# PEER feed-forward on one core: 432 columns on the dense path for 448, 16 prompt tokens moved to a second gather tile, four weight blocks split ahead of the last sub-key lists

## The diff under test

The dense path keeps 432 of the 448 columns. The 16 tokens 432 to 447 go by a second gather tile: its 128 partitions are 8 ranks x 16 tokens, and rank r has slots 16r to 16r+15, so 16 more gathers serve 16 x 128 pairs (NG = 144). Their h2 rows are transposed (extra_h2) and copied to the other seven ranks by SP (copy_h2); their choices are made second, as tile LAST, and SP moves them into the 8 x 16 form (regroup). The 16 gathers stand in the middle of each table's order (GATHERS). Their sums over the ranks are formed by a matmul with of_ex, 0 and 1, into columns 432 to 447 of the v stage's PSUM (extra_out, eight blocks before the end).

Weight blocks 0 to 3 are split earlier: low(0) and low(1) ahead of list 14, low(2) and low(3) ahead of list 15; choosing starts at step 3 (AHEAD). The comparisons of two groups are one instruction of 1024 elements. Gates are read back in 3 parts for 4. More dots and adds stand in each step. Semaphore counts follow the new order.

```diff
-ND = T - P
-PTILES = [(t * P, min(P, ND - t * P)) for t in range((ND + P - 1) // P)] + [(ND, P)]
+NC = T - P
+EX = 16
+ND = NC - EX
+PTILES = [(t * P, min(P, NC - t * P)) for t in range((NC + P - 1) // P)] + [(NC, P)]
 NPT = len(PTILES)
+LAST = NPT - 2
+EX0 = ND - PTILES[LAST][0]
+RANKS = P // EX
+EXSLOTS = SLOTS // RANKS
+NG = SLOTS + EXSLOTS
...
-PARTS = 4
+PARTS = 3
...
-STAGES = (("choose", NPT - 1), ("choose", 0), ("choose", 1), ("rows", 0), ("choose", 2), ("rows", 1), ("choose", 3),
+STAGES = (("choose", NPT - 1), ("choose", LAST), ("choose", 0), ("choose", 1), ("rows", 0), ("choose", 2), ("rows", 1),
           ("rows", 2), ("rows", 3))
+NTH = {t: n + 1 for n, t in enumerate(t for kind, t in STAGES if kind == "choose")}
...
-_s = 0
+AHEAD = 3
+_s = AHEAD
...
-        for _g in range(0, PTILES[_t][1] // TOK, 2):
+        for _g in range(0, min(PTILES[_t][1], ND - PTILES[_t][0]) // TOK, 2):
...
+FIRST_DOT = AHEAD + CHUNKS + 2
...
-SHORT_CHUNKS = (0, 1, 2, 3, 4, 7, 8, 10)
+SHORT_CHUNKS = (0, 1, 2, 3, 4, 6, 7, 8, 10)
...
     if c in ROWS_AT:
-        return 2 if c % 3 == 0 else 1
+        return 2 if c % 2 == 0 or c % 9 == 0 else 1
     if c < ROUTED:
         return int(any(c - first in SHORT_CHUNKS for first in CHOOSE_AT.values()))
     if c < NB:
-        return 2
-    return 2 if c % 24 == 0 else 1
+        return 3 if c % 2 else 2
+    return 2 if c % 6 == 0 else 1
...
+GATHERS = list(range(SLOTS // 2)) + list(range(SLOTS, NG)) + list(range(SLOTS // 2, SLOTS))
+EX_LAST = SLOTS // 2 + EXSLOTS
+EX_LANDED = 16 * (2 * RANKS - 1)
...
+        pack = at("pack", [P, 2, SLOTS], B, U32)
+        h2_ex = at("h2_ex", [P, D], B + 108288)
+        routed = at("routed", [P, 2, NG], B + 112384, U32)
+        expert, gate_s = routed[:, 0], routed[:, 1].bitcast(F32)
+        act_v = at("act_v", [P, NG], B + 113536)
+        act_g = at("act_g", [P, NG], B + 114112)
+        of_ex = at("of_ex", [P, EX], B + 114688)
+        f_ex = at("f_ex", [P, D], B + 12288)
...
+            def copy_h2():
+
+                sp.wait_ge(s["h2te"], 2)
+                for r in range(1, RANKS):
+                    sp.dma_start(h2_ex[r * EX:(r + 1) * EX], h2_ex[0:EX]).then_inc(s_ex, 16)
+
+            def regroup():
+
+                sp.wait_ge(s["chose"], NTH[LAST])
+                for r in range(RANKS):
+                    sp.dma_start(routed[r * EX:(r + 1) * EX, :, SLOTS:NG],
+                                 pack[EX0:EX0 + EX, :, r * EXSLOTS:(r + 1) * EXSLOTS]).then_inc(s_ex, 16)
+
             for c in range(2 * NB + 8):
                 if c < 2 * NB:
                     load_block(c)
                 if 0 <= c - 7 < NB:
                     store_early(c - 7)
+                if c == CHUNKS // 2:
+                    copy_h2()
+                if c == CHOOSE_AT[LAST] + CHUNKS + 6:
+                    regroup()
                 g = ROWS_AT.get(c - 8)
                 if g is not None and (g + 2) % GROUPS == 0:
...
-                if 1 <= k < NB // IBLK and (c - NB + 4) % 2 == 0:
+                if 1 <= k < NB // IBLK and (c - NB + 4) % 2 == 0 and part < PARTS:
                     load_gates(k, part)
...
-            for n in range(2 * SLOTS):
+            for n in range(2 * NG):
                 wait(pool, s["gd"], n - GB + 1)
-                table, k = (a["peer_u"], n) if n < SLOTS else (a["peer_v"], n - SLOTS)
+                table, k = a["peer_u"] if n < NG else a["peer_v"], GATHERS[n % NG]
+                if n == SLOTS // 2:
+                    pool.wait_ge(s_ex, EX_LANDED)
...
+            def extra_h2():
+
+                pe.wait_ge(s["top1"], HP - 1)
+                for k in range(KD):
+                    ins = nc.tensor.transpose(ps[0:EX, 3 + 2 * (k // 4), (k % 4) * P:(k % 4 + 1) * P], h2T[:, k, ND:NC], ident)
+                ins.then_inc(s["h2t"], 1)
...
                 u_block(b)
+                if b == 1:
+                    extra_h2()
...
+            def extra_out():
+
+                pe.wait_ge(s["gd"], NG + EX_LAST)
+                for d in range(KD):
+                    mm(ps[:, (d + 3) % 8, ND:NC], f_ex[:, d * P:(d + 1) * P], of_ex[:], False, False)
+
             for b in range(NB):
+                if b == NB - 8:
+                    extra_out()
                 v_block(b)
...
-                   then=lambda: high(0))
+                   then=lambda: (high(0), high(1)))
+
+            def extra_h2():
+                act.wait_ge(s["h2t"], 2)
+                f(h2_ex[0:EX].rearrange("p (b n) -> p b n", b=2), ps[0:EX, 3:6:2, :]).then_inc(s["h2te"], 1)
...
                     early_activation(c - 1)
+                if c == 2:
+                    extra_h2()
...
             for b in range(HP):
-                sub_tops(b)
                 if b == HP - 2:
                     low(0)
-            low(1)
+                    low(1)
+                elif b == HP - 1:
+                    low(2)
+                    low(3)
+                sub_tops(b)
...
-                if t == NPT - 1:
+                if t >= LAST:
                     step(v.scalar_tensor_tensor(pos_f[0:n], chosen[0:n, 0], float(NK), chosen[0:n, 1], ALU.mult, ALU.add))
-                    v.tensor_copy(expert[:], pos_f[:])
-                g3 = (gate_s[:] if t == NPT - 1 else chosen[0:n, 2]).rearrange("p (h k) -> p h k", h=PH)
-                v.tensor_tensor(g3, e3, ssum[0:n, 0:PH].unsqueeze(2).to_broadcast([n, PH, TOPK]), ALU.mult).then_inc(s["chose"], 1)
+                    v.tensor_copy(expert[:, 0:SLOTS] if t > LAST else pack[0:n, 0], pos_f[0:n])
+                g3 = (gate_s[:, 0:SLOTS] if t == NPT - 1 else chosen[0:n, 2]).rearrange("p (h k) -> p h k", h=PH)
+                ins = v.tensor_tensor(g3, e3, ssum[0:n, 0:PH].unsqueeze(2).to_broadcast([n, PH, TOPK]), ALU.mult)
+                if t == LAST:
+                    step(ins)
+                    ins = v.tensor_copy(pack[0:n, 1].bitcast(F32), chosen[0:n, 2])
+                ins.then_inc(s["chose"], 1)
...
-                def is_number(out, c, g):
-                    number = sel[:, c, TOK * g:TOK * g + TOK].unsqueeze(2).to_broadcast([P, TOK, NK])
-                    return v.tensor_tensor(out, iota.unsqueeze(1).to_broadcast([P, TOK, NK]), number, ALU.is_equal)
-                is_number(one_j[:, g % 4], 1, g).then_inc(s["eqj"], 1)
-                step(is_number(one_j[:, (g + 1) % 4], 1, g + 1))
-                is_number(one_i[:, g % 4], 0, g).then_inc(s["onei"], 1)
-                is_number(one_i[:, (g + 1) % 4], 0, g + 1).then_inc(s["onei"], 1)
+                def is_number(one, c):
+                    number = sel[:, c, TOK * g:TOK * (g + 2)].unsqueeze(2).to_broadcast([P, 2 * TOK, NK])
+                    return v.tensor_tensor(one[:, g % 4:g % 4 + 2].rearrange("p a u i -> p (a u) i"),
+                                           iota.unsqueeze(1).to_broadcast([P, 2 * TOK, NK]), number, ALU.is_equal)
+                is_number(one_j, 1).then_inc(s["eqj"], 1)
+                is_number(one_i, 0).then_inc(s["onei"], 2)
+                dve.wait_ge(s["eqj"], g // 2 + 1)
                 gate = sel[:, 2, TOK * (g + 1):TOK * (g + 2)].unsqueeze(2).to_broadcast([P, TOK, NK])
                 v.tensor_tensor(one_j[:, (g + 1) % 4], one_j[:, (g + 1) % 4], gate, ALU.mult).then_inc(s["onejd"], 1)
...
             def dot(n):
 
+                k = GATHERS[n]
                 dve.wait_ge(s_g[n % GB], 16 * (n // GB + 1))
-                v.tensor_tensor_reduce(gath[:, n % GB], gath[:, n % GB], h2_tok[:], 1.0, 0.0, ALU.mult, ALU.add,
-                                       act_v[:, n:n + 1]).then_inc(s["gd"], 1)
-
-            def add_slot(k):
-
-                n = SLOTS + k
+                v.tensor_tensor_reduce(gath[:, n % GB], gath[:, n % GB], h2_tok[:] if k < SLOTS else h2_ex[:], 1.0, 0.0, ALU.mult,
+                                       ALU.add, act_v[:, k:k + 1]).then_inc(s["gd"], 1)
+
+            def add_slot(m):
+
+                n, k = NG + m, GATHERS[m]
+                f_sum = f_tok if k < SLOTS else f_ex
                 dve.wait_ge(s_g[n % GB], 16 * (n // GB + 1))
                 dve.wait_ge(s["gd"], n)
-                v.scalar_tensor_tensor(f_tok[:], gath[:, n % GB], act_g[:, k:k + 1], f_tok[:], ALU.mult, ALU.add).then_inc(s["gd"], 1)
+                v.scalar_tensor_tensor(f_sum[:], gath[:, n % GB], act_g[:, k:k + 1], f_sum[:], ALU.mult, ALU.add).then_inc(s["gd"], 1)
...
             step(v.memset(f_tok[:], 0.0))
+            step(v.tensor_reduce(of_ex[:], ident.rearrange("p (r e) -> p e r", e=EX), AX.X, ALU.add))
             choosing = None
             for c in range(2 * NB):
-                if c + 2 < 2 * NB:
+                if 4 <= c + 2 < 2 * NB:
                     low(c + 2)
...
+                if c == CHUNKS - 1:
+                    dve.wait_ge(s["h2te"], 2)
+                if c == min(ROWS_AT):
+                    dve.wait_ge(s_ex, EX_LANDED)
...
                     dve.wait_ge(s["wgt"], 1)
```

(3 more changed lines are left out.)

52 lines of the change are left out of this document (24 added, 28 removed).

## The program it belongs to

```python
q = (xb @ w_pq).reshape(PEER_BLOCK, PEER_HEADS, 2, D_KEY // 2)
s = jnp.einsum('thpd,hpnd->thpn', q, sub_keys).astype(jnp.float32)
s_top, i_top = lax.top_k(s, PEER_TOPK)              # 16 of 128, twice per head
...                                                 # 256 sums per head, 16 best: f_s, e_idx
g = jax.nn.softmax(f_s, axis=-1).astype(xb.dtype)
act = jax.nn.gelu(jnp.einsum('thkd,td->thk', peer_u[e_idx], xb))
return jnp.einsum('thk,thkd->td', g * act, peer_v[e_idx])
```

## Where the time went without the edit

| | |
|---|---|
| Median of 3 runs | 1995.55 us (1993.54 to 2003.65) |
| Profiled execution | 2002.01 us, span of the core 2000.2 us |
| TensorE matmul busy | 1907.6 us, 95% |
| VectorE busy | 1429.4 us, 71% |
| ScalarE busy | 771.2 us, 39% |
| GpSimd busy | 422.4 us, 21% |
| DMA | 448.20 MB, mean 224 GB/s |

### Its profile

The page is one execution under the profiler, slowest core; times in us unless marked ns, Lnnn a source line. Parts: engine busy times, 40 slices in busy tenths (PEclk is TensorE's granted clock), DMA queues, the critical chain, the costliest instruction groups (busy, mean ns, idle before and its releaser), DMA issues.

```text
span 2000.2 us, 27342 instructions
## 1 busy us (share of the span) xinstructions
PE 1907.6 (95%) x10195; PEld 1687.8 (84%) x10195; DVE 1429.4 (71%) x2788; ACT 771.2 (39%) x1204; POOL 422.4 (21%) x340
## 2 busy tenths in 40 slices
PE   7899987898999999999999999999999999999995
PEld 1799744676988999999999999989999999999994
DVE  3586454436887789978997988766767777777776
ACT  2323244215223334763664576523333333333332
POOL 1124111003320122221221212331212112121212
PEclk9899987999999999999999999999999999999997
DMA  6443100414214776887887789999999999999971
GB/s 260 170 148 111 43 18 0 135 45 148 64 53 139 231 230 220 305 298 234 277 300 256 251 296 303 319 392 322 314 305 312 306 307 316 301 314 304 309 237 68
DMA packets 189904, 448.20 MB, mean 224 GB/s; under 512 B 15825, under 2 KB 105953, under 8 KB 185937
## 3 DMA queue, kind: packets, MB, share of 16 engines
q1 hardware_dynamic: 150752, 304.13, 46.3%
q0 software_dynamic: 39024, 142.39, 20.3%
HBM read 384.51 MB, written 61.95 MB: 223 GB/s over the span
## 4 chain that ended last, share of the span: by engine, by line
PE 87%; DVE 5%; DMA 3%; ACT 2%; issue 1%; SPq 1%; POOL 1%; POOLq 0%; DVEq 0%; ACTq 0%
PE ps L536 86%; DMA ada_w<-ada 1%; DMA w_raw<-peer_v 1%; SPq L416 1%; ACT prob L931 1%; DMA gath<-peer_u,expert 0%; POOL act_lo L473 0%; ACT act_hi L931 0%; PE ps L752 0%; DVE stats L1741 0%; PE ps L574 0%; DMA silu_row<-c_row 0%; DVE w_lo L1561 0%; DVE prob L1438 0%; POOL w_lo L466 0%
## 5 line engine op out<-in xcount | busy, mean ns | idle before, releaser
L931 ACT ACTIVATE w_hi<-w_raw 128x1024 fp32r<-128x1024 f32 (+1 forms) x303 | 319.1, 1054 | 830.0 <-PE ps L536 784.7
L536 PE MATMUL ps<-act_hi,w_hi 128*128 128x448 f32 (+1 forms) x1752 | 603.0, 344 | 19.9 <-DVE w_lo L1561 6.7
L536 PE MATMUL ps<-act_hi,w_lo 128*128 128x448 f32 (+1 forms) x1752 | 593.0, 338 | 0.0
L536 PE MATMUL ps<-act_lo,w_hi 128*128 128x448 f32 (+1 forms) x1752 | 592.6, 338 | 0.0
L1561 DVE TENSOR_TENSOR w_lo<-w_raw,w_hi 128x1024 fp32r<-128x1024 f32 x256 | 313.6, 1225 | 294.4 <-ACT w_hi L931 267.2
L536 PE MATMUL ps<-ga_hi,w_hi 128*128 128x448 f32 x1024 | 376.9, 368 | 3.6 <-DVE ga_lo L1677 3.6
L536 PE MATMUL ps<-ga_hi,w_lo 128*128 128x448 f32 x1024 | 376.8, 368 | 0.0
L536 PE MATMUL ps<-ga_lo,w_hi 128*128 128x448 f32 x1024 | 376.8, 368 | 0.0
L536 PEld LDWEIGHTS ps<-act_hi,w_hi 128*128 128x128 f32 x1752 | 333.2, 190 | 37.4 <-DVE w_lo L1561 7.4
L536 PEld LDWEIGHTS ps<-act_hi,w_lo 128*128 128x128 f32 x1752 | 332.9, 190 | 15.6
L536 PEld LDWEIGHTS ps<-act_lo,w_hi 128*128 128x128 f32 x1752 | 333.5, 190 | 14.7
(11 more groups left out here) (240 smaller groups left out, 1737.0 us busy)
## 6 DMA issues: line engine op xcount, KB each, us to landing
w_raw<-peer_uT SPq DMA_DIRECT2D x128, 512.0 KB
w_raw<-peer_v SPq DMA_DIRECT2D x128, 512.0 KB
early_activations<-e_out SPq DMA_DIRECT2D x128, 224.0 KB
dense_gates<-piece SPq DMA_DIRECT2D x28, 1024.0 KB
a_in<-early_activations SPq DMA_DIRECT2D x128, 224.0 KB, 5.5
g_in<-dense_gates SPq DMA_DIRECT2D x64, 448.0 KB
w_raw<-w_in SPq DMA_DIRECT2D x17, 512.0 KB
ada_w<-ada SPq DMA_DIRECT2D x16, 512.0 KB, 17.4
```

The source lines that it names most:

```text
L536: return nc.tensor.matmul(out, lhsT, rhs, start=start, stop=stop)
L931: return nc.scalar.activation(out, in_, func, **kw)
```

## Measured

New time over old: 0.9743, so faster.

The changed kernel took **1944.57 us** (median of 4 runs, 1941.70 to 1945.57), the kernel before 1994.55 us beside it (4 runs, 1989.94 to 2003.65): a ratio of 0.9743, with a 95% interval from 0.9716 to 0.9769. The profiled execution took 1945.57 us, its span is 1943.5 us. In a later job on one chip the ratio was 0.9742 again (0.9707 to 0.9776).

The account below looks back on a forecast made before the run. Both expert stages were taken to run at their matmuls' speed, with TensorE idle only at two seams. Terms -42.4 - 3.6 - 9.2 + 2.4 + 3.4 = -49.4 us gave 1946 us against the 1995.55 median, range 1934 to 1962.

Parts of the forecast that it names:

- Columns, -42.4: u and v stages: 16 columns fewer in 6144 matmuls, 6.9 ns each, -42.4 us.
- Two row steps, -3.6: Blocks with gate rows: 54 row steps in place of 56, each 1.78 us, -3.6 us.
- First seam, -9.2: Ahead of the u stage: early split recovers the 6.69 us wait and 2.5 us of slow clock, -9.2 us.
- The thin cover forecast for low(4): Early u stage: VectorE makes low(4) by 615.9, TensorE wants it at 616.6; 0.7 us spare, up to 2 may return.
- Added work, +2.4: TensorE: eight transposes of the 16 tokens, 0.89 us, and extra_out's eight matmuls, 1.5 us, +2.4 us.
- VectorE in the row steps, 0: Row steps: two comparisons of 1024 replace four of 512; VectorE's 5.9 of 6.48 us stays under TensorE, 0.
- Second seam, 7 us in place of 3.6: Into the v stage: 25 dots through four gather buffers make TensorE wait 7 us for 3.6, +3.4 us.
- rival A: v stage starts much later: wait 12 to 15 us, clock falls, +8 to +10 on the forecast, 1953 to 1962; 0.14.
- Rival B: v stage becomes bound by DMA: its pitch stays at 4.96 us, 21 us are lost, 1962 to 1975; 0.07.
- Rival C: Row steps: wide comparison costs 2.0 us for 1.22, kernel slower than before, 2006 us and more; 0.03.
- rival D: u and v stages: columns don't set the matmul step, only -7 us remains, 1988 us; 0.02.

Follow-up runs that it names:

- b_cols: Kernel before, with u and v matmuls taking 432 of the 448 columns, last 16 products left out; 1949.34 us, ratio 0.9753.
- b_split: Kernel before with the early split of weight blocks 0 to 3 alone, choosing still from step 0; 1986.82 us, ratio 0.9967.
- b_cmp: Kernel before with only its comparisons made two row tiles at a time, 1024 elements in one instruction; 2001.68 us, ratio 1.0048.
- a_late: Changed kernel with low(0) left early, the other three u weight blocks split as in the kernel before; 1954.60 us, ratio 0.9789 to the kernel before.
- b_again: Kernel before, unchanged, profiled once more; 1995.70 us.
- a_spread: Changed kernel with some ten dots moved out of the last 11 u blocks into earlier row steps; 1933.88 us, ratio 0.9709 to the kernel before.
- a_gb5: Changed kernel with five gather buffers in place of four; 1945.60 us, ratio 0.9763 to the kernel before.
- a_pad: Changed kernel with the gate operand's halves 448 columns apart and moved by 192 bytes; 1936.46 us, ratio 0.9729 to the kernel before.
- a_spread_pad: Changed kernel with ten dots moved earlier and gate operand halves 448 columns apart, moved 192 bytes; 1930.13 us, ratio 0.9663 to the kernel before.
- b_pad: Kernel before with both parts of the gate operand (ga_hi, ga_lo) 192 bytes further on in SBUF; 1990.32 us, ratio 0.9960.

## Looking back

### Why the prediction was right, step by step

Forecast was 1946 us, measured 1944.57, and the sum of -49.4 us stands against -50.0 between the medians. The mechanism was right: the stages run at their matmuls' step, and only the seams add to it. That the totals agree within a microsecond is luck. The kernel before had medians from 1990.1 to 1996.6 us in four jobs, and b_cols and b_split add up to 56.8 us by their medians, where the rows of their stages say some 48 (41.9 less 2.3, and 8.6). Laid beside b_cmp's profile by its stages, the changed kernel is 6.69 us (the first wait), 22.9 (u) and 22.3 (v) shorter and 2.5 longer at the end: 49.4. Two parts of that stand in no term and cancel: a v step of 195.0 ns where b_cols with the same columns has 195.8, 2.6 us, and the 2.5 us at the end. The terms:

1. **Columns, -42.4.** Right. The u step fell from 202.7 to 195.8 ns, the number forecast. b_cols measured 41.9 us of work. The term that was mis-sized is the base of the v part: it was read as 206.7 ns from the earlier trace rows, one execution, and forecast as 199.8. The v stages of four other profiles with 448 columns show 202.2 to 202.7, and after the change the step is 195.0. The chain's v piece came out at 602.91 us where 614 were forecast. It did no harm because I had set the sum against the median of the runs and not against the profiled execution alone, where 1952.6 was forecast and 1945.57 measured.
2. **Two row steps, -3.6.** Not measured alone. From b_cols to the changed kernel the u stage falls by 4.3 us. The two row steps at their forecast, blocks 0 and 1 (12.77 us in b_cols, 10.27 after, transposes included; see item 3) and the longer wait (7.92 for 6.63) would make -4.8, so the row steps are worth near 3.1.
3. **First seam, -9.2.** The total was near: 9.7 in b_split by the medians, 9.4 to 12.0 in a_late. Of its two parts the wait of 6.69 us is right, the slow clock isn't what held TensorE. By the earlier trace rows it is 15 steps in 5.77 us, 2.7 us and not 2.5. But in all five profiles without the early split u block 1 starts 7.96 to 7.97 us behind block 0, whether nine steps were slow (b_again, which then waits 1.24 us for w_lo) or 15 (the first profile, where low(1) ends at 611.66 and block 1 starts at 611.72). So low(1) set the start of block 1, and block 0 took 3.1 us more than 24 steps of 202.7 ns at either number of slow ones. By the rows the split was worth 9.8 us in the changed kernel (6.69 and 3.1), and 8.6 in b_split, whose block 3 is 1.2 us longer by its wait for low(4). The thin cover forecast for low(4), 0.7 us, held in the changed kernel, where choosing starts three blocks later: TensorE waits nowhere between u block 0 and 1290 us.
4. **Added work, +2.4.** About right, with a wrong count: the extra output is 16 matmuls in the trace and not eight, and the block they follow is 1.7 us longer, for 1.5 forecast; the transposes took 0.8, in a block of 5.49 us for 4.70.
5. **VectorE in the row steps, 0.** Right: comparisons of 1.22 us, a row step of 6.48 us, as written. a_spread shows how much room was there: three row steps in four take a second dot in it, and nothing waits for them.
6. **Second seam, 7 us in place of 3.6.** The wait was right (7.92). The slow clock behind it, which I had counted at the first seam and in rival A, I left out here: 1.9 us. Against the first profile, which had none behind its 3.61 us, the seam costs +6.2 and not +3.4; against b_again, with 1.6 us of it behind 3.75, it costs +4.5. The reason was half right. The dots stand in the chain as forecast, 16.1 us of waits for gathers. But b_cols has 6.63 us of the wait without any dot added (4.29 in b_cmp, 7.92 after), so about two thirds of the growth come with the shorter blocks, in front of loads that keep their pace, and a_gb5 shows that a fifth buffer wins nothing, since the rate stays (388 GB/s with four, 389 with five).

The Trainium skill (DMA: Bandwidth & Descriptors, Where 436 GB/s comes from) puts the bound of a core on the HBM side near 358 GB/s, the 716 of a stack divided between two cores; by that the wait was to be some 12 us. The trace shows 395 GB/s from 1285 to 1310 us and 412 from 1300 to 1312, and a wait of 7.92, so it disagrees; only one core runs here.

Rival A (a wait of 12 to 15 us) didn't come; a_gb5 with 11.05 us shows how near it was. Rival B (v bound by transfers) was wrong: the share is 1.00, and a_pad's faster step still found its weights, so a share of 1.00 left room for some 1% more. Rival C fell with the comparison's 1.22 us, rival D with the step of 195.8 ns.

What isn't explained: behind the last matmul the span of every kernel with the whole change is 2.5 us longer (32.6 for 30.1). The last store is issued 26.75 us after the v stage in both, so the difference lies behind the last row that the trace shows; I have no experiment on it.

### What to carry to other kernels

Take the price of an edit from a step that several executions share: one profiled execution can sit at another step of the same instructions (202.7 and 206.7 ns here) and shift a difference by 10 us. Where a stage begins with a wait and slow steps, ask what the next block waits for before you price the slow steps: here it was low(1), in all five traces. Where a seam is held by transfers, shortening the work ahead of it gives part of the gain back there; move demand out of the seam into a stretch with room (a_spread, the whole wait) before adding buffers, which here only let one customer of the memory overtake another (a_gb5, nothing). And count the slow clock behind the seam that stays, not only behind the one that is removed: ten of the eleven idle stretches ahead of v here, 3.08 to 11.05 us long, had it.

### What the runs showed that was not expected

- **The step of a matmul goes by where its moving operand lies.** With 432 columns in the v stage it is 195.9 and 194.1 ns in even and odd blocks when the halves of the operand lie 1728 bytes apart (five profiles), 195.8 in both when they lie 1792 apart (b_cols), and 193.3 in both when they also begin 192 bytes further on (a_pad, a_spread_pad). The 192 bytes without the distance weren't tried with 432 columns; with 448 they took 202.7 to 202.2 (b_pad, one profile). The Trainium skill (TensorE: Matmul & The Clock Gate, Back-to-back issue gap) gives N/2.4 plus 2.5 ns for what it calls the isolated gap, 182.5 here, and takes a stream with weight loads to be faster than that at large widths. None of the steps in these traces comes down to it.
- **Where the time to u block 0 varies.** In seven executions of kernels that are the same up to there or nearly so (those named after and a_), u block 0 starts between 594.30 and 603.22 us. Two of them, a_spread and a_spread_pad, part as early as the first transfer of the chain, and by 461 us they are 9 us apart; first a_spread, then a_spread_pad:

```profile
4.24 16.71 DMA ada_w<-ada
...
364.48 3.43 DMA w_raw<-w_o
...
452.17 1.82 PE ps L575 x4
```

```profile
4.18 18.35 DMA ada_w<-ada
...
369.97 4.30 DMA w_raw<-w_o
...
461.32 1.82 PE ps L575 x4
```

  In the two profiles of the changed kernel (1945.57 and 1940.89 us) 4.4 of 4.7 us arise ahead of the stages that this change touches; in the two of the kernel before it is the v step. So differences of a few microseconds are better read between stages than between totals.
- **The same wait, two clocks.** Of the eleven stretches ahead of the v stage only that of the first profile (3.61 us) is followed by steps at the full clock. Behind 3.08 us (b_pad), 3.52 (b_split) and 3.75 (b_again) the clock fell as it did behind 7.92. The one that kept its clock is also the one whose v stage steps by 206.7 ns, but the two don't need each other: in b_cmp and b_pad the rest of u block 0 steps by 206 to 207 ns behind a clock that fell, and in b_again's u blocks 1 to 24 and b_split's 4 to 24 that step comes behind waits of 1.24 and 1.08 us with the clock still up. With 432 columns no profile shows a second pace of the u step.
